# Keys and values of 1024 tokens in two pieces of 512, with the 16 leading tokens computed apart

### Which function is being tuned?

```python
def _causal_depthwise_conv(x, w):
    ch = x.shape[-1]
    return lax.conv_general_dilated(x, w[:, None, :], window_strides=(1,), padding=[(CONV_WIDTH - 1, 0)], dimension_numbers=('NWC', 'WIO', 'NWC'), feature_group_count=ch)
...
def _hybrid_mixer(h, w_in, pool_w, pool_scale, w_br_pool, conv_w, a_log, dt_bias, onorm_g, w_br_delta, w_out):
    proj = jnp.einsum('bld,dn->bln', h, w_in)
    sizes = [POOL_WIDTH, 3 * DN_WIDTH, DN_WIDTH, DN_HEADS, DN_HEADS, D_MODEL, D_MODEL]
...
    xp, qkv, z, b_logit, a_logit, gate_pool, gate_delta = jnp.split(proj, cuts, axis=-1)
...
    qkv = jax.nn.silu(_causal_depthwise_conv(qkv.astype(f32), conv_w.astype(f32)))
    q, k, v = jnp.split(qkv, 3, axis=-1)
...
    o = _gated_delta_rule_chunked(padt(q), padt(k), padt(v), padt(beta), padt(g))[:, pad:]
...
def reference(x, meta, ...):
    h = jnp.concatenate([meta_b, x], axis=1)      # 16 meta tokens, then 1024
    h = _layer_norm(h, ln0_g, ln0_b)
    mix = _hybrid_mixer(h, ...)
    h = _layer_norm(ALPHA * h + mix, ln1_g[i], ln1_b[i])
    h = h[:, N_META:]
    h = _layer_norm(ALPHA * h + _peer(h, ...), ln2_g[i], ln2_b[i])
```

### What does the change do?

The three pieces of 348, 348 and 344 tokens become two pieces of 512, which cover the 1024 tokens behind the 16 leading ones. The keys and values of the 16 leading tokens are computed apart. Their transposed activations, padded to 32 columns, are the stationary operand, and the raw float32 weights of the block (128 columns) move. Product b goes to output partitions 32j to 32j+32 with j = b mod 4, so the eight products stand in four strips and leave four partial sums. ScalarE copies these to SBUF, and one matmul with a fold matrix adds the four strips and turns the result to 128 features by 16 tokens. The products of block n+1 are issued in block n ahead of its feature block 2, the fold ahead of feature block 5. A weight load now also waits for the raw products of the block that it overwrites. The last block's copies and convolutions come in two pieces instead of three, the first of 16 + 512 tokens. In the norm phase ScalarE copies the 16 tokens out of PSUM in 8 small copies, and GpSimd zeroes the padding in 8 memsets. `BOUNDS`, with its three pieces, stays for the small logits.

```diff
@@ -60,6 +60,9 @@
 PIECES = len(BOUNDS) - 1
 PARTS_16 = (range(0, 6), range(6, 12), range(12, N_CHUNKS))
 KV_BUFS = 1
+META_COLS = 32
+KV_BOUNDS = (N_META, N_META + 512, T)
+KV_PIECES = len(KV_BOUNDS) - 1
 NH = D // 512
 
 OWN_KINDS = ["pool"] * POOL_GROUPS + ["q", "z"] * (HEADS // 2) + ["q"] * (HEADS // 2) + ["z"] * (HEADS // 2)
...
@@ -281,6 +284,9 @@
             def hi_part(n):
                 r, cols = rows_of(n), slice(first_of(n), first_of(n) + rows_of(n))
                 act.wait_ge(sig["t"], n + 1)
+                if n == 0:
+                    for b in range(DB):
+                        nc.scalar.copy(k["meta"](b)[:, 0:N_META], TP[0][:, b, 0:N_META]).then_inc(sig["meta"], 1)
                 if n == TILES - 2:
                     nc.scalar.copy(k["hT_win"][:, :, 0:LEAD], TP[n % LAG][:, :, P - LEAD:P]).then_inc(sig["window"], 1)
                 if n == TILES - 1:
...
@@ -300,6 +306,7 @@
                     act.wait_ge(sig["ba_mm"], c + 1)
                     nc.scalar.copy(k["ba"][:, PAD + BOUNDS[c]:PAD + BOUNDS[c + 1]], LG[c % 2][0:16, 0:size_of(c)]).then_inc(sig["ba_rows"], 1)
             act.wait_ge(sig["window"], 2)
+            act.wait_ge(sig["meta"], DB)
 
         @block.gpsimd
         def _(pool):
...
@@ -310,6 +317,9 @@
             masks.same()
             masks.between()
             masks.compact()
+            for b in range(DB):
+                pool.memset(k["meta"](b)[:, N_META:], 0.0).then_inc(sig["padded"], 1)
+            pool.wait_ge(sig["padded"], DB)
             pool.wait_ge(consts_in, 48)
             for n in range(TILES):
                 r, h = rows_of(n), h_of(n)
...
@@ -393,17 +403,19 @@
         diagonal = ph.sb("diagonal", [P, CHUNK])
         rate, dtb = ph.sb("rate", [P, PAIRS]), ph.sb("dtb", [P, PAIRS])
         small = lambda first, e: spare[:, first:first + NC * e].rearrange("p (c m e) -> p c m e", m=PAIRS, e=e)
-        ea, bk, GH = small(768, 1)[:, :, :, 0], small(840, 1)[:, :, :, 0], small(320, 2)
+        ea, bk, GH = small(768, 1)[:, :, :, 0], small(396, 1)[:, :, :, 0], small(260, 2)
+        PARTIAL, FOLD = spare[:, 840:840 + P], spare[:, 972:972 + N_META]
         cum, norm_sq, ks, CD = k["cum"], k["norm_sq"], k["ks"], k["chunk_decay"]
-        M = [ph.ps(f"m{u}", [P, PIECES, 512]) for u in range(2)]
+        M = [ph.ps(f"m{u}", [P, KV_PIECES, 512]) for u in range(2)]
+        MP, MT = ph.ps("meta_partial", [P, 512]), ph.ps("meta_t", [P, 512])
         X = [ph.ps(f"x{u}", [P, 512]) for u in range(2)]
         consts_in, w_in = ph.sem("consts_in"), k["w_kv_in"]
-        sig = {n: ph.sem(n) for n in ("setup", "wh", "wl", "mm", "y", "c", "silu", "ba_mm", "ba_rows", "ba_t", "ba_read", "a_act", "a_dve",
         zeroed, a_stored, gathered = ph.sem("zeroed"), ph.sem("a_stored"), ph.sem("gathered")
         own = ph.sem("dve_own")
         block = ph.block()
-        EARLY = (BOUNDS[PIECES - 1] + PAD) // CHUNK
+        EARLY = (KV_BOUNDS[1] + PAD) // CHUNK
         target = lambda n: (k["KT"], n) if n < HEADS else (k["VT"], n - HEADS)
         rows = lambda e: slice(e * CHUNK, (e + 1) * CHUNK)
         span = lambda i: slice(PARTS_16[i][0], PARTS_16[i][-1] + 1)
@@ -430,6 +442,7 @@
                          ZERO.unsqueeze(1).to_broadcast([P, N_CHUNKS, SKEWED // P])).then_inc(zeroed, 16)
             for n in range(2, N):
                 sp.wait_ge(sig["wl"], n if n > 2 else 1)
+                sp.wait_ge(sig["meta"], n if n > 2 else 1)
                 load_block(sp, k, io, "w_kv", n)
                 if n - 6 in (0, 2, 4, 6):
                     gather((n - 6) // 2)
...
@@ -446,6 +459,11 @@
             pool.memset(k["VT"][:, 0, :, 0:PAD], 0.0).then_inc(sig["setup"], 1)
             for t in (GH, ZERO, ID16, AB[:]):
                 pool.memset(t, 0.0).then_inc(sig["consts"], 1)
+            ident = k["ident"]
+            nc.gpsimd.tensor_copy(FOLD, ident[:, 0:N_META]).then_inc(sig["fold"], 1)
+            for j in range(1, P // META_COLS):
+                pool.wait_ge(sig["fold"], j)
+                nc.gpsimd.tensor_tensor(FOLD, FOLD, ident[:, j * META_COLS:j * META_COLS + N_META], ALU.add).then_inc(sig["fold"], 1)
             pool.wait_ge(sig["consts"], 4)
             nc.gpsimd.affine_select(ID16, ID16, [[1, BLK], [-1, BLK]], ALU.not_equal, 1.0, base=0, channel_multiplier=0).then_inc(sig["consts"], 1)
             pool.wait_ge(sig["g"], 1)
...
@@ -505,7 +523,31 @@
                         last = nc.tensor.matmul(gram_bank(m, i)[rows(e), j * CHUNK:(j + 1) * CHUNK], kt, kt, start=True, stop=True)
                 last.then_inc(sig["gram_raw"], 1)
 
+            def meta_rows(n):
+
+                if n == 1:
+                    pe.wait_ge(k["second_in"], 16)
+                else:
+                    pe.wait_ge(w_in[0], 16 * max(n, 1))
+                if n:
+                    pe.wait_ge(sig["partial"], n)
+                groups = P // META_COLS
+                for i in range(DB // groups):
+                    for j in range(groups):
+                        b = i * groups + j
+                        last = nc.tensor.matmul(MP[j * META_COLS:(j + 1) * META_COLS, 0:P], k["meta"](b), w_of(n)[:, b, :], start=i == 0, stop=b + groups >= DB)
+                last.then_inc(sig["meta"], 1)
+
+            def meta_turned(n):
+                if n == 0:
+                    pe.wait_ge(sig["fold"], P // META_COLS)
+                if n >= 2:
+                    pe.wait_ge(sig["y"], 2 * (n - 1))
+                pe.wait_ge(sig["partial"], n + 1)
+                nc.tensor.matmul(MT[:, n % 2 * N_META:(n % 2 + 1) * N_META], PARTIAL, FOLD, start=True, stop=True).then_inc(sig["meta_t"], 1)
+
             logits(nc, k, X[1][0:16, 0:size_of(PIECES - 1)], PIECES - 1).then_inc(sig["ba_mm"], 1)
+            meta_rows(0)
             for n in range(N):
                 u = n % 2
                 wl = WL[u][:]
@@ -514,13 +556,19 @@
                     pe.wait_ge(sig["y"], 2 * (n - 1))
                 if n == N - 1:
 
-                    for c in range(PIECES):
-                        cols = slice(BOUNDS[c], BOUNDS[c + 1])
+                    for c in range(KV_PIECES):
+                        cols = slice(KV_BOUNDS[c], KV_BOUNDS[c + 1])
                         for b in range(DB):
-                            last = mm3(nc, M[u][:, c, 0:size_of(c)], (WH[u][:, b, :], wl[:, b, :]), (k["hT_hi"][:, b, cols], k["hT_lo"][:, b, cols]), b == 0, b == DB - 1)
+                            last = mm3(nc, M[u][:, c, :], (WH[u][:, b, :], wl[:, b, :]), (k["hT_hi"][:, b, cols], k["hT_lo"][:, b, cols]), b == 0, b == DB - 1)
                         last.then_inc(sig["mm"], 1)
                     break
                 for b in range(DB):
+                    if n == 0 and b == 1:
+                        meta_turned(0)
+                    if b == 2:
+                        meta_rows(n + 1)
+                    if b == 5:
+                        meta_turned(n + 1)
                     if n == 0 and b == 2:
                         logit_rows()
                     if n == 1 and b == 3:
@@ -531,8 +579,8 @@
                         gram(gram_block[n], GRAM_AT.index(b))
                     for w, hs in ((WH[u][:], ("hT_hi", "hT_lo")), (wl, ("hT_hi",))):
                         for h in hs:
-                            for c in range(PIECES):
-                                last = nc.tensor.matmul(M[u][:, c, 0:size_of(c)], w[:, b, :], k[h][:, b, BOUNDS[c]:BOUNDS[c + 1]],
+                            for c in range(KV_PIECES):
+                                last = nc.tensor.matmul(M[u][:, c, :], w[:, b, :], k[h][:, b, KV_BOUNDS[c]:KV_BOUNDS[c + 1]],
                                                         start=b == 0 and w is not wl and h == "hT_hi", stop=b == DB - 1 and w is wl)
                 last.then_inc(sig["mm"], 1)
 
@@ -549,12 +597,22 @@
                     act.wait_ge(sig["mm"], n - 1)
                 nc.scalar.copy(WH[n % 2][:], w_of(n)).then_inc(sig["wh"], 1)
 
+            def partial(n):
+                act.wait_ge(sig["meta"], n + 1)
+                if n:
+                    act.wait_ge(sig["meta_t"], n)
+                nc.scalar.copy(PARTIAL, MP[:, 0:P]).then_inc(sig["partial"], 1)
+
+            def take_meta(n):
+                act.wait_ge(sig["meta_t"], n + 1)
+                nc.scalar.copy(Y[:, TAPS - 1:TAPS - 1 + N_META], MT[:, n % 2 * N_META:(n % 2 + 1) * N_META]).then_inc(sig["y"], 1)
+
             def take(n):
                 act.wait_ge(sig["mm"], n + 1)
                 if n:
                     act.wait_ge(sig["c"], n)
-                nc.scalar.copy(Y[:, TAPS - 1:TAPS - 1 + BOUNDS[2]].rearrange("p (a b) -> p a b", a=2), M[n % 2][:, 0:2, 0:size_of(0)]).then_inc(sig["y"], 1)
-                nc.scalar.copy(Y[:, TAPS - 1 + BOUNDS[2]:], M[n % 2][:, 2, 0:size_of(2)]).then_inc(sig["y"], 1)
+                take_meta(n)
+                nc.scalar.copy(Y[:, TAPS - 1 + N_META:].rearrange("p (a b) -> p a b", a=2), M[n % 2][:]).then_inc(sig["y"], 1)
 
```

(28 more changed lines are left out.)

### What does the profiler show before the change?

One profiled execution on the slowest core, in us unless ns is written; L12 is line 12 of the kernel. 1 busy time (PEld: TensorE's weight loads), 2 busy tenths in 40 slices (PEclk: granted clock), 3 DMA queues, 4 the chain that ended last, 5 costly groups with the idle time before them and its releaser, 6 DMA issues. The chain is left out here.

```text
span 998.0 us, 13513 instructions; the slowest of 8 cores (986.2 to 998.0 us)
## 1 busy us (share of the span) xinstructions
PE 786.5 (79%) x5154; PEld 563.5 (56%) x5154; DVE 571.4 (57%) x1247; ACT 259.9 (26%) x539; POOL 281.4 (28%) x290
## 2 busy tenths in 40 slices
PE   1699999999977867999979778866667676767766
PEld 1479888899976746888854575322223222323322
DVE  5934756568842535777742374664646465654444
ACT  3534343323241632323210114121212121211111
POOL 5520011100000006787700032433334323332310
PEclk9999999999988997999989789898887988787789
DMA  6163223332068630111559669999999999999995
GB/s 195 63 76 81 48 49 67 71 70 79 9 197 244 210 127 28 41 39 38 164 210 310 219 193 337 335 341 327 333 341 325 345 333 342 331 335 336 331 333 188
DMA packets 64675, 200.63 MB, mean 201 GB/s; under 512 B 31188, under 2 KB 37844, under 8 KB 46692
## 3 DMA queue, kind: packets, MB, share of 16 engines
q0 software_dynamic: 18432, 134.23, 39.8%
q1 hardware_dynamic: 28356, 62.76, 21.5%
q10 hardware_dynamic: 17824, 2.79, 1.6%
HBM read 194.21 MB, written 5.55 MB: 200 GB/s over the span
## 5 line engine op out<-in xcount | busy, mean ns | idle before, releaser
L1563 PE MATMUL peer_acc<-peer_rows,peer_diag 128*128 128x512 f32 x176 | 95.1, 701 | 39.2 <-ACT peer_diag L1603 39.2
L1563 PE MATMUL peer_acc<-kT,peer_diag 128*128 128x512 f32 x168 | 90.4, 687 | 38.1 <-ACT peer_diag L1603 38.1
L1563 PE MATMUL peer_acc<-vT,peer_diag 128*128 128x512 f32 x168 | 89.1, 679 | 32.2 <-ACT peer_diag L1603 32.2
L1563 PEld LDWEIGHTS peer_acc<-peer_rows,peer_diag 128*128 128x128 f32 x176 | 38.9, 227 | 95.1 <-issue 47.6
L1563 PEld LDWEIGHTS peer_acc<-kT,peer_diag 128*128 128x128 f32 x168 | 36.0, 221 | 90.8 <-ACT peer_diag L1603 48.0
L1655 DVE SCALAR_TENSOR_TENSOR peer_rows<-peer_rows,h_own 128x1024 f32<-128x1024 f32 x44 | 53.2, 1225 | 53.4 <-DMA peer_rows<-in_peer_uv,peer_idx 53.2
L1563 PEld LDWEIGHTS peer_acc<-vT,peer_diag 128*128 128x128 f32 x168 | 35.8, 219 | 83.5 <-issue 42.4
L1655 DVE SCALAR_TENSOR_TENSOR vT<-vT,h_own 128x1024 f32<-128x1024 f32 x42 | 51.1, 1227 | 53.6 <-DMA vT<-in_peer_uv,peer_idx 53.6
L535 PE MATMUL kv_m<-hT_hi,kv_wh 128*128 128x348 f32 x360 | 81.8, 335 | 0.0
L1598 ACT ACTIVATE peer_gelu<-peer_hid 128x4 f32<-128x4 f32 (+2 forms) x36 | 7.4, 205 | 278.2 <-DVE vT L1655 97.9
L1655 DVE SCALAR_TENSOR_TENSOR kT<-kT,h_own 128x1024 f32<-128x1024 f32 x42 | 51.1, 1225 | 49.0 <-DMA kT<-in_peer_uv,peer_idx 48.9
(11 more groups left out here) (329 smaller groups left out, 1398.4 us busy)
## 6 DMA issues: line engine op xcount, KB each, us to landing
own_wg<-in_w_gates SPq DMA_DIRECT2D x8, 1024.0 KB, 6.7
w_kv<-in_w_kv SPq DMA_DIRECT2D x15, 512.0 KB, 4.5
w_own<-in_w_own SPq DMA_DIRECT2D x10, 512.0 KB, 5.6
own_w<-in_w_own SPq DMA_DIRECT2D x10, 512.0 KB, 6.1
kT<-in_x SPq DMA_DIRECT2D x8, 512.0 KB, 5.0
vT<-in_w_branches SPq DMA_DIRECT2D x1, 4096.0 KB, 21.9
mix_w_out<-in_w_out SPq DMA_DIRECT2D x1, 4096.0 KB
kT<-in_w_query SPq DMA_DIRECT2D x4, 1024.0 KB, 27.0
```

The source lines that it names most:

```text
L1563: last = nc.tensor.matmul(ACC[:, c, :], DIAG[s % DIAGS][:], ROWS[s % RING][:, D + c * 512:D + (c + 1) * 512], start=False, stop=s == SLOTS ...
```

### How long did it take before?

| | us |
|---|---|
| median of 3 runs | 1002.01 (1000.69 to 1002.39) |
| profiled execution, device time | 999.7 |
| its span, slowest core (core 5) | 998.0 |
| its span, other cores | 986.2 to 997.6 |
| TensorE busy | 786.5 (79%) |
| VectorE busy | 571.4 (57%) |
| ScalarE busy | 259.9 (26%) |
| GpSimd busy | 281.4 (28%) |

### Faster or slower?

The edit cost 1.5% of the run time.

| | before | after |
|---|---|---|
| median, us | 1001.39 (1000.69 to 1002.39, 4 runs) | 1020.42 (1017.57 to 1058.53, 4 runs) |
| ratio to before | 1 | 1.0152, interval 1.0098 to 1.0205 |
| span of the slowest core, profiled | 998.0 | 1016.0 |
| spans of the other cores | 986.2 to 997.6 | 994.6 to 1010.9 |
| TensorE busy, slowest core | 786.5 | 812.0 |

The changed kernel is 1.5% slower, about 15 us.

The account below looks back on a forecast made before the run. The prediction took TensorE to bound the keys and values phase. Fifteen blocks at +0.43 us (6.5 us), +0.7 us for block 0, about +1 us for copies and -0.4 us at the end summed to +7.8 us: 1009.5 us, range 1002 to 1019.

Parts of the forecast that it names:

- TensorE's stream only: Keys and values phase: TensorE is the limit, nine tenths busy or nearly so, its matmuls following one another without a gap.
- 24 steps of two matmuls instead of three: Each keys and values block: two 512-column matmuls take 0.456 us against 0.475 us for three, saving about 0.47 us.
- 16 records in four strips: Each keys and values block: the 16 leading tokens' float32 products add 0.65 us to TensorE, way in and out included.
- fold: Each keys and values block: two TensorE records that add the four partial sums cost about 0.25 us.
- block without other small products: Keys and values phase: added products less the saving make a block grow 0.43 us, fifteen blocks 6.5 us.
- That the strips run together: Keys and values blocks: four strips at once need about 0.47 us for 16 records, judged by Gram products in two halves.
- without it the block would pay 0.12 us for a record: Slower case, strips not running together: 16 x 0.12 us a block instead of 0.65 adds 19 us, about 1028 us.
- The embedding phase: Embedding's ping-pong, ahead of keys and values: eight small ScalarE copies add about 1 us.
- the first block's products ahead of the phase: Before the keys and values phase: the products of block 0 add 0.7 us.
- The end of the phase: Last block's convolutions on VectorE, about 2.2 us for each of three pieces: two pieces save about 0.4 us.
- The strongest way to be wrong: Keys and values blocks: strip records hide almost wholly in neighbouring matmuls, 15 x 0.4 us off, about 997 us; faster 0.13.

### Why was the prediction right in direction and half the size?

The forecast was slower, 1009.5 us from 1002.01 us, by 7.5 us, within 1002 to 1019 us. Measured was a ratio of 1.0152 (1.0098 to 1.0205), some 15 us. That is 1017.2 us from the same start, inside the range near its upper end; the median of all four runs, 1020.42 us, lies just beyond it. That the range held owes much to its width: two thirds of the loss came by a path that the forecast did not have.

**The main cause: a store that left late on ScalarE's queue.** In three of the 16 weight blocks (4, 6 and 8) TensorE has a decay product that needs a buffer filled anew by GpSimd, and GpSimd may fill it only when ScalarE's store of the buffer's old content, the chunk matrices, has landed. The changed kernel makes ScalarE copy the partial sums of the 16 tokens before it issues that store. The copy waits for products that TensorE ends about 3.3 us into the next block, so the store left 3.3 us behind the start of ScalarE's copy of the previous block's sums instead of 0.4 us, GpSimd's and TensorE's next steps came later, and TensorE stood idle 2.6 us on average instead of 1.0 us. Behind 11 of the 24 gaps (three on each of eight cores) it then ran for a stretch at half clock (0.50 granted), behind none before; a block with such a stretch took 18.28 us, one without 16.65 us. With the store put ahead of the copy, and nothing else changed, the idle time was gone, the ratio fell from 1.0152 to 1.0050 (1.0025 to 1.0075), and the three blocks went from 17.40 to 14.02 us. With the late store alone put into the kernel before, the ratio was 1.0152 (1.0069 to 1.0235), and these blocks grew from 14.50 to 18.99 us. The prediction had counted TensorE's stream only, which it took to be without a gap, though the kernel before already had gaps of up to 1.7 us in these blocks; it followed no other engine's queue to what stood behind the new wait. This is the step that it left out, and about 10 of the 15 us.

**The stream: the right terms, two of them mis-sized.** The forecast was that a block saves 0.47 us by wider pieces and pays 0.65 us for the strips and 0.25 us for the fold, net 0.43 us. Measured:

| term | forecast | measured |
|---|---|---|
| 24 steps of two matmuls instead of three | -0.47 | -0.23 |
| 16 records in four strips | +0.65 | +0.77 |
| fold | +0.25 | +0.22 |
| block without other small products | +0.43 | +0.77 |

The saving was taken from 512-column matmuls of a later phase at 0.228 us each; in the stream of this phase a pair takes 0.464 us, not 0.456 us, and the three matmuls before took 0.473 us, not 0.475 us. These differences, 0.01 us together, are 2% of a step but half of the gain. With raw products and fold left out a plain block took 11.13 us instead of 11.36 us, which is where the small saving is read; the phase ended 3.2 us earlier, and the whole kernel's ratio was 1.000 (0.9967 to 1.0034). With everything in place and the store ahead of the copy, the plain block stayed at 12.13 us and the kernel 0.5% slower than before, 5 us (2.5 to 7.5). That is the price of the products for the 16 tokens less the gain of the wide pieces, and the forecast of 7.5 us stood for just this. It came that close with a block's net mis-sized by 0.34 us, 5 us over 15 blocks: in the blocks with other small products the stream grew by less (0.58 us on most cores), and gaps that the kernel before had were closed. So part of that agreement is luck.

Two sums of the forecast are slightly off. 24 steps of 0.475 - 0.456 us save 0.46 us and not 0.47, and a sum of +7.8 us gives 1009.8 us and not 1009.5.

**That the strips run together** was forecast from products in two halves of the array, and it held. In four strips the 16 records cost 0.77 us, in one strip 2.07 us, 2.7 times as much. The Trainium skill, in "TensorE: Matmul & The Clock Gate", "Measured speedup vs the span model", gives 2.38 times for three tiles of 32 columns; the trace agrees in kind, with four strips and 128 moving columns here. The forecast that without it the block would pay 0.12 us for a record was right within a tenth (0.129 us).

**The embedding phase** was to cost about 1 us for eight small copies on ScalarE. They took 0.68 us in all. The phase of keys and values started its big matmuls at 60.1 us against 59.6 us (medians of the cores, which lie up to 3 us apart), so neither this 1 us nor the 0.7 us forecast for the first block's products ahead of the phase can be told from the scatter.

**The end of the phase** was to gain 0.4 us by two convolutions instead of three; from TensorE's last big matmul to VectorE's end it was 3.5 us instead of 3.8 us, a gain of 0.3 us.

**The strongest way to be wrong** was named as strips that hide in the neighbouring matmuls. They did not: the 16 records cost 0.77 us, where a quarter of the 2.07 us that they take in one strip would be 0.52 us. The trace has TensorE's weight loads pause 0.37 us ahead of the records and 0.20 us behind them; that this break of the stream is the reason was not tried. The forecast's 997 us for that case also asks for more than it says: 15 x 0.4 us off 1009.5 us is 1003.5 us, and strips hidden wholly, 0.65 us a block, give about 1000 us.

### What carries over to other kernels?

When a change adds a wait to an in-order engine, list what stands behind that instruction on the same queue, the DMA issues above all, and follow each to what it releases. An engine that is busy a quarter of the time can still hold back the one that sets the pace. A gain of a few hundredths in a step should be read from a row of the same stream, since the error of a rate taken elsewhere can be as large as the gain. Before padding is split off to make round pieces, price the work of the remainder at its own rate: here it cost 0.99 us a block against 0.23 us saved.

### What did the runs show of the hardware that was not expected?

- A gap of TensorE can cost more than itself, and its length alone does not say whether it will. In the changed kernel the granted clock fell to 0.50 (1.2 GHz) behind a gap of 2.25 us on one core and stayed at 1.00 behind one of 2.88 us on another. With two pieces of 512 and no products for the 16 tokens, it fell behind four gaps of 1.83 us and not behind three others of the same length. A block with a fall took about 1.6 us more than one with a gap alone, in both kernels. Behind the gaps of the kernel before, up to 1.67 us, it never fell. The Trainium skill, in "TensorE: Matmul & The Clock Gate", "Why this matters for your kernels", advises against idle gaps of some length between bursts of matmuls, as the clock falls back. The trace agrees that it does, but it did so here behind gaps shorter than that section names.
- A fold with 32 stationary rows cost 0.51 us of the stream and one with 128 rows 0.22 us, both with 16 moving columns. Why the smaller one costs more is open.
- The second weight block of the phase (block 1) varied from 12.4 to 17.6 us between the cores of one kernel (that with the late store alone). This scatter of up to 5 us is why single spans of a core say little about a change of 3 us. One source shows in the kernel with the store ahead of the copy: on core 1 TensorE waited 2.9 us for the load of the weights that the raw products read, the clock fell behind it, and the block took 17.32 us; on core 7 it did not wait, and the block took 12.81 us. Where the raw products are absent the block scatters too, and there the source is open.
